# The last expert pair's w2 products in two halves of the output columns

**Profile.** One profiled execution on the slowest core, in us unless ns is written; L12 is line 12 of the kernel. 1 busy time (PEld: TensorE's weight loads), 2 busy tenths in 40 slices (PEclk: granted clock), 3 DMA queues, 4 the chain that ended last, 5 costly groups with the idle time before them and its releaser, 6 DMA issues. The chain is left out here.

```text
span 2374.0 us, 25829 instructions
## 1 busy us (share of the span) xinstructions
PE 2127.2 (90%) x9822; PEld 1363.8 (57%) x9822; DVE 753.9 (32%) x1151; ACT 539.8 (23%) x938; POOL 168.4 (7%) x167
## 2 busy tenths in 40 slices
PE   6999998999988888968799779999999999999997
PEld 5888885777766776847677533343343333433343
DVE  4221211333335655753222212222222222222223
ACT  4222122434324334342122110011111111111110
POOL 0000000000002232431000000000000000000000
PEclk8999999999998998979899879999999999999999
DMA  5333331233333020141731489999999999999996
GB/s 213 109 116 132 113 134 54 94 102 118 101 126 98 10 97 13 49 122 29 236 124 54 169 332 394 418 415 418 415 418 418 418 421 420 420 421 416 417 416 272
DMA packets 141020, 549.70 MB, mean 232 GB/s; under 512 B 19395, under 2 KB 44070, under 8 KB 89126
## 3 DMA queue, kind: packets, MB, share of 16 engines
q1 hardware_dynamic: 128918, 512.26, 55.4%
q0 software_dynamic: 12048, 36.71, 4.4%
HBM read 526.90 MB, written 30.41 MB: 235 GB/s over the span
## 5 line engine op out<-in xcount | busy, mean ns | idle before, releaser
L2053 PE MATMUL ps<-e_raw,e_xT 128*64 128x512 f32 x2016 | 454.5, 601 | 1.2 <-ACT e_xT L1930 1.2
L2053 PEld LDWEIGHTS ps<-e_raw,e_xT 128*64 128x64 f32 x2016 | 140.9, 139 | 284.2 <-issue 282.5
L2062 PE MATMUL ps<-e_raw,e_hT 128*64 128x512 f32 x1024 | 223.3, 594 | 0.9 <-DVE e_hT L2007 0.9
L1972 DVE TENSOR_TENSOR x<-ps,x 128x2048 f32<-128x2048 f32 x60 | 137.5, 2292 | 225.7 <-PE ps L2082 225.7
L432 PE MATMUL ps<-hT_hi,w_hi 128*128 128x512 f32 x512 | 200.3, 391 | 6.4 <-DVE w_lo L409 6.4
L433 PE MATMUL ps<-hT_lo,w_hi 128*128 128x512 f32 x512 | 200.0, 391 | 0.0
L434 PE MATMUL ps<-hT_hi,w_lo 128*128 128x512 f32 x512 | 199.9, 390 | 0.0
L179 PE MATMUL ps<-hT_hi,f_hi 128*128 128x512 f32 x384 | 158.8, 413 | 2.7 <-PEq L88 2.7
L409 DVE TENSOR_TENSOR w_lo<-w_raw,w_hi 128x2048 fp32r<-128x2048 f32 x32 | 73.2, 2292 | 265.0 <-ACT w_hi L368 265.0
L180 PE MATMUL ps<-hT_lo,f_hi 128*128 128x512 f32 x384 | 153.2, 399 | 0.0
L181 PE MATMUL ps<-hT_hi,f_lo 128*128 128x512 f32 x384 | 152.8, 398 | 0.0
(11 more groups left out here) (328 smaller groups left out, 2791.8 us busy)
## 6 DMA issues: line engine op xcount, KB each, us to landing
e_raw<-in_w SPq DMA_DIRECT2D x380, 1024.0 KB, 11.2
w_raw<-in_w_in SPq DMA_DIRECT2D x32, 1024.0 KB, 5.1
f_raw<-in_w_in SPq DMA_DIRECT2D x48, 512.0 KB, 4.0
o_raw<-in_w_o SPq DMA_DIRECT2D x16, 1024.0 KB, 5.3
proj_scratch<-p_stage POOLq DMA_DIRECT2D x8, 1024.0 KB, 8.7
s_qkv<-proj_scratch SPq DMA_DIRECT2D x8, 768.0 KB, 6.2
proj_scratch<-f_stage SPq DMA_DIRECT2D x12, 512.0 KB, 4.9
d_raw<-proj_scratch SPq DMA_DIRECT2D x8, 768.0 KB, 7.4
```

The lines of the kernel that those rows point to most:

```text
L1972: nc.vector.tensor_tensor(x2[:, t, :], ps[:, YB:YB + 4, :].rearrange("p c n -> p (c n)"), x2[:, t, :], ALU.add).then_inc(added, 1)
L2053: mm = nc.tensor.matmul(ps[HALF[u], bank, :], xT[:, k, HALF[u]], w[:, u, j * FE:(j + 1) * FE], start=k == 0, stop=k == KT - 1)
L2062: mm = nc.tensor.matmul(ps[HALF[u], YB + c, :], hT[:, k, HALF[u]], w[:, u, c * FE:(c + 1) * FE], start=k == 0, stop=k == KC - 1)
```

**Timings so far.**

| | before |
|---|---|
| median of 3 runs | 2376.97 us |
| the profiled execution | 2375.58 us |
| its span | 2374.0 us |
| TensorE busy | 2127.2 us (90%) |
| VectorE busy | 753.9 us (32%) |
| ScalarE busy | 539.8 us (23%) |
| DMA, mean over the span | 232 GB/s |

**Task.**

```python
def expert_block(args):
    xb, e = args
    hid = jax.nn.silu(xb @ w1[e]) * (xb @ w3[e])
    return hid @ w2[e]
...
y_assign = y_slots[dest] * sorted_gate[:, None].astype(y_slots.dtype)
y = jnp.zeros((n_tok, d_), h.dtype).at[sorted_tok].add(y_assign.astype(h.dtype))
return y.reshape(b_, s_, d_)
...
x = x + hierarchical_moe(h, w_group[l], b_group[l], w_expert[l], b_expert[l],
                         w1[l], w3[l], w2[l])
```

**Patch.** In the last pair, the four w2 chunks are cut another way: d = 8 and 9 hold columns 0 to 1023 (two parts of the inner dimension each), d = 10 and 11 columns 1024 to 2047. Each transfer now takes, in each partition, two pieces of 4 KB that lie 8 KB apart. After d = 10 TensorE makes the sums of the first half, then the products of d = 11, then the sums of the second half. High and low parts of a half follow its own chunks. Additions cover 1024 columns and use two sets of two banks; each half tile of 512 KB is stored by itself, eight stores in place of four.

```diff
@@ load, in block.sync @@
+                    if halves and d >= 8:
+                        h = d // 2 % 2
+                        sp.dma_start(raw[:, n, u].rearrange("p (k n) -> p k n", k=2), io.w2_v[:, bass.ds(experts[u], 1), :].rearrange(
+                            "p e (k n) -> p (e k) n", n=D)[:, d % 2 * 2:d % 2 * 2 + 2, h * HC:(h + 1) * HC]).then_inc(raw_in[n], 16)
+                        continue
...
-            for t in range(NT):
-                sp.wait_ge(added, full * NT + (NT + t + 1))
-                sp.sem_inc(sp_go, 1)
-                sp.dma_start(io.out[t * P:(t + 1) * P, :], x2[:, t, :]).then_inc(stored, 16)
-            sp.wait_ge(stored, NT * 16)
+            for h in range(2):
+                cols = slice(h * HC, (h + 1) * HC)
+                for t in range(NT):
+                    sp.wait_ge(added, full * NT + (NT * (h + 1) + t + 1))
+                    sp.sem_inc(sp_go, 1)
+                    sp.dma_start(io.out[t * P:(t + 1) * P, cols], x2[:, t, cols]).then_inc(stored, 16)
+            sp.wait_ge(stored, 2 * NT * 16)
...
-                act.wait_ge(used[DOWN_END], i * 2 + 2)
                 for c in range(4):
+                    act.wait_ge(used[HALF_END if final and c < 2 else DOWN_END], i * 2 + 2)
...
+            def last_add(k, h, t):
+                at = x2[:, t, h * HC:(h + 1) * HC]
+                dve.wait_ge(sum_mm, k * NT + (h * NT + t + 1))
+                nc.vector.tensor_tensor(at, ps[:, SUMS[t % 2]:SUMS[t % 2] + 2, :].rearrange("p c n -> p (c n)"), at,
+                                        ALU.add).then_inc(added, 1)
...
+                    if final and c % 2:
+                        for t in range(NT):
+                            last_add(i + 1, c // 2, t)
...
+            def down_half(i, d):
+
+                w = chunk(i, d, False)
+                for kr in range(2):
+                    k = d % 2 * 2 + kr
+                    for c in range(2):
+                        for u in range(2):
+                            mm = nc.tensor.matmul(ps[HALF[u], YB + d // 2 % 2 * 2 + c, :], hT[:, k, HALF[u]],
+                                                  w[:, u, kr * HC + c * FE:kr * HC + (c + 1) * FE], start=k == 0, stop=k == KC - 1)
+                mm.then_inc(used[d % E_RING], 1)
+
+            def last_sums(k, h):
+                pe.wait_ge(lo_done, k * 4 + (2 + 2 * h))
+                for t in range(NT):
+                    if t >= 2 or h:
+                        pe.wait_ge(added, k * NT + (NT + h * NT + t - 1))
+                    for c in range(2):
+                        out, part = ps[:, SUMS[t % 2] + c, :], slice((2 * h + c) * 512, (2 * h + c + 1) * 512)
+                        nc.tensor.matmul(out, selT[:, t * P:(t + 1) * P], y_hi[:, part], start=True, stop=False)
+                        mm = nc.tensor.matmul(out, selT[:, t * P:(t + 1) * P], y_lo[:, part], start=False, stop=True)
+                    mm.then_inc(sum_mm, 1)
...
+                if final:
+                    for d in (8, 9, 10):
+                        down_half(i, d)
+                    pe.wait_ge(selt_done, i + 1)
+                    last_sums(i, 0)
+                    down_half(i, 11)
+                    last_sums(i, 1)
+                    return
                 for d in range(8, 12):
                     down(i, d, first)
```

More of the change, by code:

```diff
@@ L1863, in expert_stage @@
         XR = KT // 4
-        LAST = ((YB, YB + 2), (XB, G))
+        SUMS = (XB, G)
+        HALF_END = 9 % E_RING
+        HC = D // 2
         HALF = (slice(0, SLOTS), slice(SLOTS, P))
@@ L1876, in _, with load @@
         def _(sp):
-            def load(i, d, experts, uses):
+            def load(i, d, experts, uses, halves=False):
                 n = d % E_RING
@@ L1891, in pair @@
                 for d in range(E_RING + (E_PRE if first else 0), E_STEPS):
-                    load(i, d, experts, i * 2 + 1)
+                    load(i, d, experts, i * 2 + 1, final)
                 if not final:
@@ L2022, in _ @@
             pair(full, False, True)
-            for t in range(NT):
-                last_add(full + 1, t)
         @block.tensor
@@ L2119, in _ @@
             pair(full, False, True)
[L2120 to L2123, removed]
 def program(nc, io):
```

**Predicted.** A serial chain was taken to bound the tail: products, parts, sums and additions, last store. The last addition 3.6 us earlier, plus 1.3 for the smaller last store, less 0.3 for the queue, saved 4.6: 2372.4 us, range 2370.8 to 2374.8.

**Effect.** New time over old: 0.9984, so close to no change.

The changed kernel takes 2372.03 us (median of 17 runs, 2369.43 to 2380.71), the kernel before 2375.76 us on the same footing (17 runs, 2373.28 to 2381.61): 3.7 us less, a ratio of 0.9984 with a 95% interval of 0.9977 to 0.9991. The gain is real but lies within 0.2%.

A forecast was written before the change was run, and what follows sets the result against it.

The forecast's parts named there:

- The total: Whole kernel: 2372.4 us, 4.6 us saved; chances 0.46 faster by over 0.2%, 0.49 within 0.2%, 0.05 slower.
- the last addition's term: Tail's sums and additions: the last addition ends at 2363.6 us, 3.6 us earlier than before.
- the term behind it: Last store, 512 KB in place of 1,024: saves 1.3 us, of which the store queue may give back 0.3.
- its main doubt: TensorE's clock after its idle stretch: a fall, with 0.43 us a product in place of 0.23, would cost about 1 us.
- What bounds the tail is a serial chain: Last 40 us: products, high and low parts, sums alternating with slower VectorE additions until 2367.2, then 6.8 us store and close.
- Hidden beside the last quarter: First half's additions and stores run beside the last quarter of the w2 products, which takes 3.5 us.
- The way to slower: Waits in the first half's sums lower the clock for all that follows: some 8 us more, ending at 2380 us; slower 0.05.

**Why the prediction was right, and where its sum was not.**

The main cause of the measured 3.7 us is the early start of half the output's stores. In the kernel before, 4.2 MB of stores run through the DMA queue almost without a break for 10.3 us, and the kernel ends 14.0 us after its first store is issued. The changed kernel sends 2.1 MB ahead, so that only half of that train is left at the end. With nothing but these early stores held back until the second half was added, the changed kernel's tail grew from 33.0 to 38.0 us (counted, as all tails here, from the last pair's first w2 product) and it took 2377.18 us, against 2374.87 us of before beside it (ratio 1.0007, 0.9997 to 1.0016): nothing of the gain is left. These 5.0 us are not a share of the 3.9. The gain comes in as 1.9 us by which the last addition ends earlier (28.2 in place of 30.0) and 2.0 us less behind it (4.8 in place of 6.8), and neither reaches the end of the kernel unless half of the train has gone ahead.

- **The total.** Forecast 2372.4 us, measured 2372.03; forecast 4.6 us of gain, measured 3.7 by the medians and 3.9 by the traces. The single terms were less good than the sum: the last addition's term was too large and the term behind it too small. That the total time was met within 0.4 us is luck besides: the forecast started from 2376.97 us, the median of 3 runs, and 17 runs put before at 2375.76, so that 1.2 us too high a start covered 0.9 us too large a gain.
- **The last addition, forecast 3.6 us earlier, came 1.9 us earlier.** This term was mis-sized, by 1.7 us. 0.9 us of it is the clock: the prediction named the fall as its main doubt and priced it at about 1 us, but left it out of the sum. TensorE idled 2.3 us before the second half's sums, the granted clock went to 0.50 less than a microsecond after they began, and a product took 0.43 us in place of 0.23. With nine idle products put into the gap the clock stayed at 1.00, the last addition ended 0.9 us earlier and the kernel took 2370.86 us. The other 0.8 to 0.9 us are small terms: the first half's four tiles pushed the start of the last chunk's products to 15.2 us in place of the forecast 14.8, the chunk ran 0.15 us longer than forecast, and the second half's tiles, even with the clock held, 0.35 us longer. The Trainium skill, in TensorE: Matmul & The Clock Gate, Part 1 on what is actually happening, says that the default state is throttled and activity releases the throttle. The traces here agree, with 1.00 in every stretch of the last sums when TensorE had been kept busy ahead of them, and a fall to 0.50 in the midst of them when it had not.
- **Behind the last addition, forecast 1.0 us less, 2.0 us went** (6.8 to 4.8). This term was too small. The prediction took 1.3 us for the half size of the last store and gave back 0.3 for the queue. By the traces all of the 2.0 us lies in the last store: it landed 4.7 us after its issue in before and 2.8 us in the changed kernel, and from there both need 1.95 us to the end. It was before whose queue was behind: additions of 2.3 us fed stores that need 2.5 us each, and they landed after 4.3 us at first and 4.7 at last, a drift of 0.4; in the changed kernel the additions, slowed by the clock, let the queue rest. Size and drift together make 1.7 of the 2.0 us. Most of the rest is one of the 16 DMA engines, which in before finished its part of the last store 0.3 us behind the others (0.1 at the first store, so that some of the drift is this too) and in the changed kernel with them. The Trainium skill, in DMA: Bandwidth & Descriptors, on the anatomy of one DMA on the GpSimd path, gives about 2.0 us fixed and the bytes at 436 GB/s; by it, as an estimate, 1,024 KB land in 4.4 us and 512 KB in 3.2. The traces have 4.5 us in before and a median of 2.9 us in after, on the queue of SyncE: near to both. Where stores queue, the traces part from it: 5.7 us (median) for 1,024 KB when the changed kernel issued whole stores.
- **"What bounds the tail is a serial chain", with VectorE the slower.** This step was incomplete. A second bound stood as close: the store queue, from its first store. Five kernels whose 4.2 MB all go in one train end 13.5 to 14.1 us after their first issue (one of them 15.0, where a packet of instructions held up one DMA engine), though the last addition ends anywhere from 6.7 to 8.2 us after it in the kernels of before's order, and 3.9 to 4.0 us after it where the changed kernel's stores were made late. Splitting the stores in before without any other change moved its first store 1.1 us ahead and the end of its trace 1.0 us ahead (by the times no sure gain: 2373.7 us against 2375.37, a ratio of 0.9994, 0.9984 to 1.0004). And with the changed kernel's additions intact but whole stores behind them, the kernel took 2376.4 us, no gain at all (1.0001, 0.9992 to 1.0011).
- **"Hidden beside the last quarter."** True of the trace, but nearly without worth. With the first half's sums put behind all four w2 chunks, so that none of the last quarter's products ran beside them, the tail took 33.3 us, 0.3 above the changed kernel's, and the kernel 2372.32 us, 2.6 us less than the before beside it. What the order by halves buys is that the first half's high and low parts are ready when the products end: even without the overlap the additions start 5.3 us earlier than in before (15.1 in place of 20.4) and the stores 6.1 us (16.8 in place of 22.9).
- **The way to slower** (the clock down through the last chunk and both halves' sums, 8 us more) did not come: the clock was at 1.00 through the first half's sums and the last chunk, whose products took 3.65 us; only the second half's sums met the fall.

**What to carry to other kernels.**

At the end of a kernel, count the output's bytes at the rate that the queue shows, from the first store: here 4.2 MB need 10.3 us whatever the engines do, and a faster chain ahead of the last store gained little here unless the first store moved. Cut the last unit of work so that part of the output is final early, and store it at once; where exactly the remaining products stand mattered little here (0.3 us). If an idle stretch of TensorE precedes its last products, price a fall of the clock in the sum itself and not as a doubt: two kernels here paid about 1 us in their additions for idle stretches of 2.3 and 3.5 us.

**What the runs showed of the hardware.**

- From the end of the last store's last packet 2.3 to 2.4 us pass to the end of the span, in all eight traces: in the changed kernel it ends at 30.7 us and the span at 33.0, in before at 34.4 and 36.8 us (from the last pair's first w2 product).
- Transfers in 4 KB pieces, 8 KB apart on one side, ran as fast as whole rows of 8 KB: stores of 512 KB at 389 to 415 GB/s in a full queue (the eight in one train), against 374 to 445 in most slices of before; the last loads at 407 GB/s in three microseconds of after, against 412 in three of before.
- A packet of instructions can hold up a store. In the trace of the kernel before with TensorE kept busy, one packet of 16 KB on an instruction queue took 1.54 us as the first store began, and meanwhile only fifteen of the 16 DMA engines moved the store. One engine then trailed the others by 1.7 to 1.8 us at each of the four stores, they landed after 5.8 to 6.2 us in place of 4.3 to 4.7, and behind the last addition 8.3 us passed in place of 6.8. In no other of the eight traces did a packet of this size fall among the last stores.
